# First norm and output projection of an RWKV-7 layer joined to their neighbouring programs, with a new order in the recurrence's slots

## The chip, the cores and the metric

One Trainium2 chip, 8 cores. Each core computes one of the 8 sequences of the batch, with no traffic between cores. The metric is the device time of the slowest core in microseconds (us). Times below are of one profiled execution, on its slowest core (core 6), unless a median of runs is named.

## What is computed

Two decoder layers over `x` of shape (8, 2048, 1024), float32. On one core, with T = 2048 tokens and D = 1024 channels:

```
h  = rms_norm(x, norm_g[0,0])
h  = rwkv7_time_mix(h)            # projections, decays, a recurrence over all tokens,
                                  # group norm, gate, then  @ w_o
x  = x + rms_norm(h, norm_g[0,1])
h  = conv_ffn(rms_norm(x, norm_g[0,2]))   # up (1024 -> 5632), width-3 causal conv, gelu gate, down
x  = x + rms_norm(h, norm_g[0,3])
k, v = shared_kv(x)
h  = sliding_window_attention(rms_norm(x, norm_g[1,0]), k, v)
x  = x + rms_norm(h, norm_g[1,1])
x  = x + rms_norm(conv_ffn(rms_norm(x, norm_g[1,2])), norm_g[1,3])
```

`rwkv7_time_mix` blends each token with the one before it (six blends with weights `mu`), projects to r, k, v and low-rank decay, rate and gate, and carries a 64x64 state per head from token to token. The kernel computes that recurrence in chunks of 64 tokens.

## The kernel before

**Layout.** Channels lie on the 128 partitions, in 8 chunks; tokens lie along the free axis, in 4 groups of 512 (`tg`). All SBUF tiles are cut from one `arena` at fixed offsets, so parts of the program reuse each other's space. `xT` holds x in float32, `hT` the normalised x in bf16 (later overwritten in place by the recurrence's output, then called `zT`).

**Programs.** The kernel is a sequence of blocks. In each, every engine has its own hand-written instruction list with semaphore waits (`w.wait_ge`), and between blocks all engines meet. An instruction list is strictly in order: an instruction that waits holds up everything behind it on its engine. The blocks are:

1. `setup` (L135): two loads (`cst`, `par`) on SP, and VectorE (DVE) casts of the constants.
2. `prenorm` (L163): SP loads x in four DMAs of 2 MB (L160). Per token group, ScalarE (ACT) squares 8 chunks (L189), TensorE (PE) sums them over channels with a matrix of ones (L200), ACT takes the root (L192), DVE the reciprocal (L208) and then 8 scaled products into `hT` (L211).
3. `lora_weights` (L276): GpSimd (POOL) loads the low-rank weights (L282 to L288) and scales them by `mu` (L293, L294).
4. `rwkv` (L301): the recurrence, below.
5. `rwkv_out` (L1018), with `PostNorm` (L218): POOL loads `w_o` (L1029), SP loads x again. Per token group, PE makes 8 outputs of 8 matmuls each (L237), DVE copies each out of PSUM (L249), ACT squares it (L263), PE sums (L242), ACT takes the root (L266), DVE the reciprocal (L251), POOL multiplies by it (L273), and DVE multiplies by the gain and adds to x (L255).
6. `tail` (L1050): both ConvFFNs and the attention. It begins with the norm of the first ConvFFN for token groups 0 and 1: squares (L1388 on ACT, L1780 on POOL), sums (L1159), Ln and Exp in place of root and reciprocal (L1397, L1399), scaled products (L1549). Then `layer(0)`: 44 up-projections for tokens 0 to 1023 (L1174), each followed by ACT's bias (L1406), two DVE convolution taps (L1556, L1558) and a halo copy (L1560), gelu (L1411) and the gate product on POOL (L1724); then 8 down-projections (L1188), and the same again for tokens 1024 to 2047. The squares, sums and products of token groups 2 and 3 stand between these.

**The recurrence's slots.** `rwkv` works on 32 units; a unit is one chunk of 128 channels (two heads) over 512 tokens. Each engine's list is a loop over 35 slots. In slot `u`, the engines prepare unit v = u+1 (projections and decays), build and invert the chunk matrices of unit u, and take four of the sequential state steps `s` for the pair of units before. The order within a slot is written by hand, per engine; it is the one thing that the slot's length depends on besides the instructions. The steps named below:

- preparing v: `logits` (PE L429, L430), `rates` (ACT L685 to L688), `scan` (DVE L806, L808), `key` and `receptance` projections (PE L406; DVE L816, L840, L843), `decays` (ACT L705, L706), `products` (POOL, four: L947, L950, L954, L956), `key_scale` (DVE L834, which makes `bt`), `value` projection (PE L406, ACT L712), `bonus` (PE L482; DVE L850, L854), `value_tokens` and `key_tokens` (PE L488, L498; ACT L723, L727);
- matrices of u: `matrices_b` (PE L511, L515; DVE L859, L861), `matrices_k` (PE L523; DVE L865), then five `power` (PE L538, L539; ACT L733, L735) and five `inverse` (PE L550; DVE `factor`, L875);
- a state step: `step_w` (PE L569, L570; ACT L739), `step_u` (PE L577; ACT L744), `step_s` (PE L585, L586; DVE L883, L887; POOL L973), `step_y` (PE L595 to L597). DVE's `step_s(s)` waits for POOL's `step_s(s-1)`;
- the group norm of finished outputs: ACT `output` (L750, L751), PE `variance` (L603) and `output_scale` (L458), DVE L892 and `normalise` (L897), POOL `variance` (L961 to L966) and `output` (L983, L988).

After every eighth unit the next group's blends are made (`mixed`, DVE L790 and L799) and its low-rank projections (`hidden`, PE L418 and L420).

The order of the first part of a slot on DVE and on POOL, before:

```
# DVE (L900 on)                            # POOL (L998 on)
matrices_b(u); variance(u-3)               weights(u+2); one(u); variance(u-3)
matrices_k(u); scan(v); key(v)             output(u-3)
normalise(u-3); step_s(s)                  step_s(s); products(v)
factor(u,2); key_norm(v); factor(u,3)      step_s(s+1); step_s(s+2)
receptance(v); step_s(s+1); key_scale(v)   chunk_decay(v); step_s(s+3)
```

Of the kernel before, what the change touches and what calls it, by code (L numbers as in the profile page):

```python
# [14 lines left out]
NPAR = 544  # L15
# [6 lines left out]
ASZ = 201664  # L22

# [14 lines left out]
class KB:  # L38
    def __init__(self, nc, es, dram):
# [9 lines left out]
        self.xT = self.f32(OFF_X, 8 * T).rearrange("p (c t) -> p c t", c=8)  # L49
# [85 lines left out]
def setup(k):  # L135
    d = k.d
    d_cst, v_set = k.sem("d_cst"), k.sem("v_set")

    def sp(e, w):
        e.dma_start(out=k.cst[:], in_=d["cst"][:, :]).then_inc(d_cst, 16)  # L140
        e.dma_start(out=k.par[:, 0:NPAR], in_=d["par"][:, :]).then_inc(d_cst, 16)

    def dve(e, w):
        w.wait_ge(d_cst, 32)
        e.tensor_copy(k.cstb[:], k.cst[:])
        e.tensor_scalar(k.par[:, NPAR:NPAR + 48], k.par[:, 64:112], -1.0, 1.0, ALU.mult, ALU.add)
        e.tensor_scalar(k.par[:, NPAR + 48:NPAR + 64], k.par[:, 112:128], 0.5, None, ALU.mult)
        e.tensor_scalar(k.par[:, NPAR + 64:NPAR + 72], k.par[:, 136:144], -2.0, 2.0, ALU.mult, ALU.add)
        e.tensor_scalar(k.par[:, NPAR + 72:NPAR + 80], k.par[:, 144:152], 0.5, None, ALU.mult)
        e.tensor_scalar(k.par[:, NPAR + 80:NPAR + 88], k.par[:, 152:160], 8.0, None, ALU.mult).then_inc(v_set, 1)  # L150
        w.wait_ge(v_set, 1)

    k.run(sp=sp, dve=dve)


def load_x(k, e, w, d_x, free):

    for tg in range(4):
        free(tg)
        e.dma_start(out=k.xT[:, :, tg * 512:(tg + 1) * 512], in_=k.d["x"][tg, :, :, :]).then_inc(d_x[tg], 16)  # L160


def prenorm(k, gvec, tmp_off, inst, load=False):  # L163
    k.wreset(tmp_off)
    sq = k.walloc(8 * 512, BF16).rearrange("p (c t) -> p c t", c=8)
    t1 = k.walloc(512, F32)
    rstd = k.walloc(512, F32)
    a_sq, p_ss, a_rt, v_rs, v_h, g_h0 = (k.sem(n) for n in ("a_sq", "p_ss", "a_rt", "v_rs", "v_h", "g_h0"))

    def pool(e, w):  # L170
        for c in range(8):
            ins = e.memset(k.hT[:, c, 0:1], 0.0)
        ins.then_inc(g_h0, 1)
        w.wait_ge(g_h0, inst + 1)

    d_x = [k.sem("d_x%d" % i) for i in range(4)]

    def sp(e, w):
        load_x(k, e, w, d_x, lambda tg: None)

    def act(e, w):
        for tg in range(4):
            g = 4 * inst + tg
            if load:
                w.wait_ge(d_x[tg], 16)
            for c in range(8):
                if g > 0:
                    w.wait_ge(p_ss, 8 * (g - 1) + c + 1)
                e.activation(sq[:, c, :], k.xT[:, c, tg * 512:(tg + 1) * 512], AF.Square).then_inc(a_sq, 1)  # L189
            w.wait_ge(p_ss, 8 * g + 8)  # L190
            w.wait_ge(v_rs, g)
            e.activation(t1, k.bank(7), AF.Sqrt, bias=k.eps_rms, scale=1.0 / D).then_inc(a_rt, 1)  # L192

    def pe(e, w):
        for tg in range(4):
            g = 4 * inst + tg
            w.wait_ge(a_rt, g)
            for c in range(8):
                w.wait_ge(a_sq, 8 * g + c + 1)
                e.matmul(k.bank(7), k.onesb, sq[:, c, :], start=c == 0, stop=c == 7).then_inc(p_ss, 1)  # L200

    def dve(e, w):
        for tg in range(4):
            g = 4 * inst + tg
            w.wait_ge(a_rt, g + 1)
            if load:
                w.wait_ge(d_x[tg], 16)
            e.reciprocal(rstd, t1).then_inc(v_rs, 1)  # L208
            w.wait_ge(v_rs, g + 1)
            for c in range(8):  # L210
                e.scalar_tensor_tensor(k.hT[:, c, 1 + tg * 512: 1 + (tg + 1) * 512], k.xT[:, c, tg * 512:(tg + 1) * 512],  # L211
                                       k.pcol(gvec, c), rstd, ALU.mult, ALU.mult).then_inc(v_h, 1)
            w.wait_ge(v_h, 8 * g + 8)

    k.run(pe=pe, act=act, dve=dve, pool=pool, sp=sp if load else None)


class PostNorm:  # L218


    def __init__(self, k, off, gvec, inst):
        k.wreset(off)
        self.k, self.gvec, self.inst = k, gvec, inst
        self.o = k.walloc(8 * 512, F32).rearrange("p (c t) -> p c t", c=8)
        self.sq = k.walloc(8 * 512, BF16).rearrange("p (c t) -> p c t", c=8)
        self.t = k.walloc(512, F32)
        self.r = k.walloc(512, F32)
        self.p_pr, self.v_po, self.a_ps, self.p_ps, self.a_pt, self.v_pr, self.g_pm, self.v_px = (
            k.sem(n) for n in ("p_pr", "v_po", "a_ps", "p_ps", "a_pt", "v_pr", "g_pm", "v_px"))

    def pe(self, e, w, wo, src, tg):
        k, P = self.k, self.inst * 4 + tg
        for oc in range(8):
            if 8 * P + oc >= 4:
                w.wait_ge(self.v_po, 8 * P + oc - 3)
            for kk in range(8):
# [1712 lines left out]
```

## Time and profile before

| what | us |
|---|---|
| median of 3 runs (lowest, highest) | 2704.09 (2596.8, 2824.95) |
| the profiled execution's own time | 2601.17 |
| its span, first to last instruction, slowest core | 2599.6 |
| spans of the 8 cores | 2576.5 to 2599.6 |
| busy: PE, DVE, ACT, POOL | 2029.0, 1643.2, 1110.4, 1044.2 |

The time outside the span is 1.6 us. A busy share is the mean over stages with different limits, so the rows below are taken by stage. In a timeline row the numbers are the start, the length, the engine and line, what is written and read, how many instructions were merged, and in brackets how long the engine was idle before it and what ended that.

### The profile page before, as it was taken

To read this page: it belongs to the slowest core of one execution; us is meant where nothing else is said; L and a number is where in the kernel's file an instruction comes from. 1 tells how busy PE (TensorE), PEld (TensorE's weight loads), DVE (VectorE), ACT (ScalarE), POOL (GpSimd) and SP (SyncE) were. 2 spreads that over 40 slices of the span, in tenths; PEclk is the share of its full clock that TensorE was granted. 3 is DMA by queue.
4 is the path that set the end of the run, shared out by engine and by line. 5 is a ranking of instruction groups with operands and counts; after the bars stand their busy time and mean duration, and the time that the engine had idled before them with its cause. 6 is when DMAs were issued, how large, how long until landed. Compare 5 with 4: busy or idle time off the path is not lost.

```text
span 2599.6 us, 61634 instructions; the slowest of 8 cores (2576.5 to 2599.6 us)
## 1 busy us (share of the span) xinstructions
PE 2029.0 (78%) x23556; PEld 1085.1 (42%) x23840; DVE 1643.2 (63%) x2279; ACT 1110.4 (43%) x1723; POOL 1044.2 (40%) x1052
## 2 busy tenths in 40 slices
PE   2477777777777776264899999996888799999994
PEld 0145445545554555121344444443444344444441
DVE  5466766676667665166677188348577677619824
ACT  3155455545554554011554155323446555324411
POOL 0334345434544453234444065253243264308514
PEclk8689888988988987587899999998999899999997
DMA  4312021202111210320444446511001043446542
GB/s 144 47 36 39 14 39 27 39 14 39 27 27 26 39 27 3 61 102 0 69 74 74 72 74 120 120 33 33 1 1 18 1 70 65 73 73 112 100 79 79
DMA packets 55279, 136.15 MB, mean 52 GB/s; under 512 B 8112, under 2 KB 8112, under 8 KB 54736
## 3 DMA queue, kind: packets, MB, share of 16 engines
q0 software_dynamic: 38320, 99.76, 23.3%
q1 hardware_dynamic: 16672, 32.43, 3.7%
q8 instruction: 196, 3.21, 0.5%
q14 instruction: 91, 0.75, 0.1%
HBM read 223.53 MB, written 8.39 MB: 89 GB/s over the span
## 4 chain that ended last, share of the span: by engine, by line
PE 40%; DVE 4%; issue 3%; ACT 3%; DMA 1%; POOL 1%; DVEq 0%; ACTq 0%; POOLq 0%
PE pp L1174 19%; PE pp L1188 12%; PE pp L1271 2%; PE pp L1251 2%; DMA arena<-w_down 1%; ACT arena L1461 1%; DVE arena L1582 1%; PE pp L1305 1%; DVE arena L1549 1%; PE pp L1291 1%; DVE arena L1588 1%; PE pp L1159 1%; PE pp L1222 1%; POOL arena L1724 1%; DVE arena L1604 1%
## 5 line engine op out<-in xcount | busy, mean ns | idle before, releaser
L1174 PE MATMUL pp<-arena 128*128 128x512 bf16 x2761 | 611.6, 381 | 14.4 <-DVE arena L1549 6.5
L1174 PEld LDWEIGHTS pp<-arena 128*128 128x128 bf16 x2816 | 275.4, 98 | 348.9 <-issue 22.7
L1724 POOL TENSOR_TENSOR arena<-arena 128x1024 bf16<-128x1024 f32 x88 | 220.3, 2503 | 245.8 <-DVE arena L1560 118.9
L1188 PE MATMUL pp<-arena 128*128 128x512 bf16 x1380 | 309.9, 382 | 7.6 <-DMA arena<-w_down 6.1
L1406 ACT ACTIVATE arena<-pp,par_sb 128x1024 f32<-128x1024 f32 x176 | 211.3, 1202 | 240.9 <-PE pp L1174 234.4
L1556 DVE SCALAR_TENSOR_TENSOR arena<-pp,par_sb,arena 128x1023 f32<-128x1023 f32 x176 | 225.2, 1280 | 110.5 <-ACT arena L1406 109.9
L406 PE MATMUL pp<-arena 128*128 128x512 bf16 x645 | 212.5, 436 | 65.9 <-DVE arena L799 32.9
L1558 DVE SCALAR_TENSOR_TENSOR arena<-pp,par_sb,arena 128x1022 f32<-128x1022 f32 x176 | 225.6, 1282 | 18.7 <-DVE arena L1556 0.5
L1188 PEld LDWEIGHTS pp<-arena 128*128 128x128 bf16 x1408 | 138.2, 98 | 175.4 <-issue 11.9
L1577 DVE COPY arena<-pp 128x512 f32<-128x512 f32 x64 | 41.2, 686 | 256.5 <-PE pp L1188 256.5
L973 POOL TENSOR_TENSOR arena<-arena 128x128 f32<-128x128 f32 x128 | 52.8, 413 | 352.1 <-DVE arena L883 352.1
L875 DVE TENSOR_TENSOR arena<-pp,arena 128x512 bf16<-128x512 f32 x160 | 110.4, 690 | 123.8 <-PE pp L550 123.5
L733 ACT ACTIVATE arena<-pp 128x1024 bf16<-128x1024 f32 x128 | 130.7, 1021 | 78.9 <-PE pp L539 76.0
L1417 ACT ACTIVATE arena<-arena 128x512 bf16<-128x512 f32 x64 | 39.3, 629 | 272.2 <-DVE arena L1577 272.2
L1461 ACT ACTIVATE arena<-pp,arena 128x256 bf16<-128x256 f32 x256 | 100.4, 476 | 116.7 <-DVE arena L1604 116.7
L1701 POOL DMA_DIRECT2D arena<-w_up x176 | 99.4, 567 | 104.0 <-PE pp L1174 47.2
L739 ACT ACTIVATE arena<-pp 128x128 bf16<-128x128 f32 x128 | 35.0, 274 | 199.6 <-PE pp L570 199.2
L887 DVE TENSOR_TENSOR arena<-arena 128x128 bf16<-128x128 f32 x128 | 104.5, 817 | 22.2 <-DVE arena L883 22.2
L237 PE MATMUL pp<-arena 128*128 128x512 bf16 x250 | 64.9, 421 | 67.6 <-DVE arena L249 37.7
L539 PE MATMUL pp<-arena 64*64 64x64 bf16 x2560 | 108.3, 202 | 7.6 <-issue 7.5
L1411 ACT ACTIVATE arena<-arena 128x1024 f32<-128x1024 f32 x88 | 92.5, 1051 | 47.1 <-DVE arena L1563 28.7
L1604 DVE TENSOR_REDUCE arena<-pp 128x4 f32<-128x1024 f32 x64 | 78.2, 1221 | 43.8 <-PE pp L1296 43.6
(230 smaller groups left out, 4292.2 us busy)
## 6 DMA issues: line engine op xcount, KB each, us to landing
arena<-w_up POOLq DMA_DIRECT2D x176, 256.0 KB, 4.7
arena<-w_rkv POOLq DMA_DIRECT2D x32, 768.0 KB, 6.7
arena<-w_down POOLq DMA_DIRECT2D x32, 704.0 KB, 7.2
arena<-x SPq DMA_DIRECT2D x8, 2048.0 KB, 23.5
y<-arena SPq DMA_DIRECT2D x32, 256.0 KB, 3.0
arena<-w_q SPq DMA_DIRECT2D x16, 256.0 KB, 3.7
arena<-w_o_rwkv POOLq DMA_DIRECT2D x1, 2048.0 KB, 21.3
arena<-w_kv SPq DMA_DIRECT2D x8, 256.0 KB, 5.9
```

Of the source, the lines that this page charges most:

```text
L406: ins = e.matmul(k.bank(bk), wr[v % 2][:, i, kk, :], mix[i][:, kk, :], start=kk == 0, stop=kk == 7)
L539: ins = e.matmul(AB[hs[h], 512 + n * 64:512 + (n + 1) * 64], X[hs[h], n, :], XT[hs[h], n, :], start=True, stop=True)
L733: e.activation(XX[s % 2].rearrange("p x n s -> p (x n s)"), AB[:, :], AF.Copy).then_inc(a_X, 1)
L875: e.tensor_tensor(out, eight(BC), Tp[s % 2], ALU.add).then_inc(v_T, 1)
L887: e.tensor_tensor(Sb[(n + 1) % 2][:, c:c + 2, :], St, pcs[:, q % 3, :, n:n + 1].to_broadcast([128, 2, 64]), ALU.mult).then_inc(v_Sb, 1)
L1174: ins = e.matmul(pair(hf, n)[:, g * 512:(g + 1) * 512], wup[slot(n)][:, kk, :], hF[hf][:, kk, g * 512:(g + 1) * 512], start=kk == 0, stop= ...
L1188: ins = e.matmul(down_bank(hf, oc, g), wdn[oc % 2][:, kk, :], G[:, kk, g * 512:(g + 1) * 512], start=kk == 0, stop=kk == 21)
L1406: e.activation(cv[n % 4], pair(hf, n), AF.Identity, bias=cb(l, ch), scale=cw(l, 2, ch)).then_inc(a_cv, 1)
L1461: ins = e.activation(Pb[i % 2][:, hh, :], S[i % 2][:, hh * 256:(hh + 1) * 256], AF.Exp, bias=nm[i % 4][:, hh:hh + 1])
L1556: e.scalar_tensor_tensor(C[:, 1:1024], ps[:, 0:1023], cw(l, 1, ch), C[:, 1:1024], ALU.mult, ALU.add).then_inc(v_c1, 1)
L1558: e.scalar_tensor_tensor(C[:, 2:1024], ps[:, 0:1022], cw(l, 0, ch), C[:, 2:1024], ALU.mult, ALU.add)
L1724: e.tensor_tensor(G[:, i, :], cv[b], cv[b + 1], ALU.mult).then_inc(g_G, 1)
```

## The change

- **Head.** `setup`, `prenorm` and `lora_weights` are no longer blocks of their own; their work opens the block of `rwkv`. SP issues the four x loads right behind `cst` and `par`. The norm uses Ln and Exp on ACT in place of root (ACT) and reciprocal (DVE). POOL issues the three wide low-rank loads first, the rest and the scaling after the first token group is normalised. For the first token group, the differences that the blends need are made on POOL, not on DVE.
- **x layout.** `xT` is stored token group by token group, so each 2 MB load writes 16 KB in one run per partition, where it wrote 8 runs of 2 KB.
- **Slots.** The order within a slot is rewritten on PE, DVE and POOL, and a little on ACT.
- **Output projection.** `rwkv_out` and `PostNorm` are gone. `w_o` is loaded by POOL in slot 31, into space that the blends no longer need. The 32 outputs are made at the start of `tail`, all 256 matmuls in one run on PE, with the copies out of PSUM shared between DVE (even) and ACT (odd), and with the squares, sums, products and updates, and the next norm's squares and products, placed between them some outputs later. The product and update of the last token group (`z_norm(3)`, `z_update(3)`) are placed in the first ten up-projections of `layer(0)`; the norm of token groups 2 and 3 is moved from up-projections 0 to 35 to 10 to 43.
- **Space.** The tail's regions `RG` and `R` change places.

The core of the diff:

```diff
+    # rwkv, SP
+        e.dma_start(out=k.cst[:], in_=d["cst"][:, :]).then_inc(d_cst, 16)
+        e.dma_start(out=k.par[:, 0:NPAR], in_=d["par"][:, :]).then_inc(d_cst, 16)
+        load_x(k, e, w, d_x, lambda tg: None)
     # rwkv, PE
+        for tg in range(4):
+            norm_stat(tg)
         hidden(0, 0)
         for u in SLOTS:
+            if a: logits(v)
             if b: matrices_b(u)
-            if a: logits(v)
+            if u >= 3: variance(u - 3)
             if a: key(v, 0)
-            if u >= 3: variance(u - 3)
             if ch: step_w(s)
             if a: key(v, 1)
             if a: key(v, 2)
+            if b: matrices_k(u)
             if a: key(v, 3)
-            if b: matrices_k(u)
-            if ch: step_u(s)
             if a: receptance(v, 0)
             if a: receptance(v, 1)
+            if ch: step_u(s)
+            if a: key_norm(v)
             if ch: step_s(s)
...
             if a: value(v, 0)
             if a: value(v, 1)
-            if ch: step_u(s + 2)
             if a: value(v, 2)
+            if b: power(u, 5)
+            if ch: step_s(s + 2)
             if b: inverse(u, 5)
-            if b: power(u, 5)
+            if a: value(v, 3)
             if ch: step_y(s + 2)
-            if ch: step_s(s + 2)
-            if a: value(v, 3)
             if a: bonus(v)
     # rwkv, ACT: the first norm
+        for tg in range(4):
+            for c in range(8):
+                norm_square(tg, c)
+            norm_rstd(tg)
+        w.wait_ge(v_h, 32)
         hidden(0)
     # rwkv, DVE
+        constants()
+        for tg in range(4):
+            for c in range(8):
+                normed(tg, c)
         mixed(0)
...
             if u >= 3: variance(u - 3)
+            if a: scan(v)
             if b: matrices_k(u)
-            if a: scan(v)
             if a: key(v)
+            if ch: step_s(s)
             if u >= 3: normalise(u - 3)
-            if ch: step_s(s)
+            if a: key_norm(v)
             if b: factor(u, 2)
-            if a: key_norm(v)
-            if b: factor(u, 3)
             if a: receptance(v)
             if ch: step_s(s + 1)
+            if b: factor(u, 3)
             if a: key_scale(v)
     # rwkv, POOL
-            if u + 2 < NU: weights(u + 2)
             if b: one(u)
             if u >= 3: variance(u - 3)
-            if u >= 3: output(u - 3)
+            if u + 2 < NU: weights(u + 2)
+            if u == NU - 1: out_weights()
             if ch: step_s(s)
             if a: products(v)
+            if u >= 3: output(u - 3)
             if ch: step_s(s + 1)
             if ch: step_s(s + 2)
+            if ch: step_s(s + 3)
             if a: chunk_decay(v)
-            if ch: step_s(s + 3)
     # tail, PE
+        for q in range(32):
+            z_out(q)
+            if q >= 3: z_stat(q - 3)
+            if q == 23: pre_stat(0, 0)
+        z_stat(29)
+        z_stat(30)
         pre_stat(0, 1)
+        z_stat(31)
     # tail, ACT
+        for q in range(32):
+            if q % 2 == 1: z_copy(q)
+            z_square(q)
+            if q in (10, 18, 26): z_rstd(q // 8 - 1)
+            if 13 <= q < 21: pre_square(0, 0, q - 13)
+            if q == 25: pre_rstd(0, 0)
+            if q >= 24: pre_square(0, 1, q - 24)
         pre_rstd(0, 1)
+        z_rstd(3)
     # tail, DVE
+        for q in range(32):
+            if q % 2 == 0: z_copy(q)
+            if 12 <= q < 20: z_update(0, q - 12)
+            if 22 <= q < 30: z_update(1, q - 22)
+            if q >= 26: scaled(0, 0, q - 26)
+        for c in range(6, 8):
+            scaled(0, 0, c)
+        for oc in range(3):
+            z_update(2, oc)
+        for c in range(8):
+            scaled(0, 1, c)
+        for oc in range(3, 8):
+            z_update(2, oc)
     # tail, POOL, after five loads of w_up
+        for tg in range(3):
+            for oc in range(8):
+                z_norm(tg, oc)
```

## Rows read from the trace of the kernel before

**Rows 1.** The chain of waits, its first long piece: us from start, length, what.

```profile
1236.69 3.52 PE pp L1159 x7
```

**Rows 2.** Busy time by stage: length, then PE, PEld, DVE, ACT, POOL, clock.

```profile
0.00:109.00 109.00, 29.99 (x81) 8.59 (x82) 57.54 (x75) 26.94 (x45) 16.85 (x32) 0.74 0.45 111
109.00:1080.00 971.00, 701.43 (x16529) 464.82 (x16686) 642.59 (x1057) 487.11 (x848) 423.37 (x510) 0.87 0.15 27
1080.00:1256.00 176.00, 81.56 (x305) 32.59 (x312) 97.79 (x84) 32.08 (x50) 61.92 (x47) 0.71 0.27 72
1256.00:2600.00 1344.00, 1215.99 (x6641) 579.08 (x6760) 845.33 (x1066) 564.31 (x780) 542.04 (x463) 0.96 0.36 63
```

**Rows 3.** Timeline of the head, 0 to 140 us, all engines.

```profile
8.82 14.10 SPq L160 DMA_DIRECT2D arena<-x  x4
20.56 1.28 ACT L189 ACT_TABLE_LOAD   x1 [20.56 <-DMA arena<-x]
27.80 3.35 DVE L208 RECIPROCAL arena<-arena 128x512 f32<-128x512 f32 x1 [19.33 <-ACT arena L192]
33.38 4.27 ACT L189 ACTIVATE arena<-arena 128x512 bf16<-128x512 f32 x8 [0.24 <-DMA arena<-x]
58.53 5.39 DVE L211 SCALAR_TENSOR_TENSOR arena<-arena,par_sb 128x512 bf16<-128x512 f32 x8
102.19 2.07 DVE L799 SCALAR_TENSOR_TENSOR arena<-arena,par_sb 128x512 bf16<-128x512 f32 x3
109.30 4.81 PE L406 MATMUL pp<-arena 128*128 128x512 bf16 x12 [7.45 <-DVE arena L799]
```

**Rows 4.** One line, `scan`: ns min/median/max, first and last start.

```profile
L806 DVE TENSOR_TENSOR_SCAN arena<-arena x32: 1214/1214/1220, 109.0 to 990.8; 128x512 f32<-128x512 bf16 x32
```

**Rows 5.** Timeline of one slot, by engine, 640 to 669 us.

```profile
641.44 1.02 ACT L727 ACTIVATE arena<-pp 128x1024 bf16<-128x1024 bf16 x1 [0.73 <-PE pp L498]
644.69 1.15 ACT L688 ACTIVATE arena<-arena,cst_sb 128x1024 f32<-128x1024 f32 x1
646.16 1.23 DVE L865 TENSOR_TENSOR arena<-pp,cstb_sb 128x1024 bf16<-128x1024 f32 x1 [1.65 <-PE pp L523]
650.01 0.71 ACT L706 ACTIVATE arena<-arena,cst_sb 128x512 f32<-128x512 f32 x1
650.76 1.15 POOL L983 TENSOR_TENSOR arena<-arena 128x512 f32<-128x512 f32 x1 [2.26 <-DVE arena L897]
653.64 1.17 POOL L947 TENSOR_TENSOR arena<-arena 128x512 bf16<-128x512 f32 x1
657.44 1.25 POOL L956 TENSOR_TENSOR arena<-arena 128x512 f32<-128x512 f32 x1
657.44 1.40 DVE L887 TENSOR_TENSOR arena<-arena 128x128 bf16<-128x128 f32 x1 [0.17 <-DVE arena L883]
664.57 0.52 DVE L887 TENSOR_TENSOR arena<-arena 128x128 bf16<-128x128 f32 x1 [0.17 <-DVE arena L883]
667.89 1.02 ACT L727 ACTIVATE arena<-pp 128x1024 bf16<-128x1024 bf16 x1 [0.65 <-PE pp L498]
```

**Rows 6.** DVE's timeline in the last slots, which hold state steps alone.

```profile
1038.90 0.69 DVE L897 TENSOR_TENSOR arena<-pp,arena 128x512 f32<-128x512 f32 x1 [3.97 <-PE pp L458]
```

**Rows 7.** Timeline from the recurrence's end to the first up-projections, all engines.

```profile
1078.26 1.26 POOL L988 TENSOR_TENSOR arena<-arena 128x512 bf16<-128x512 f32 x1
1105.63 4.79 PE L237 MATMUL pp<-arena 128*128 128x512 bf16 x11 [29.68 <-DMA arena<-w_o_rwkv]
...
1154.27 7.08 PE L237 MATMUL pp<-arena 128*128 128x512 bf16 x31
1160.30 12.35 DVE L255 SCALAR_TENSOR_TENSOR arena<-arena,par_sb 128x512 f32<-128x512 f32 x8 [1.58 <-POOL arena L273]
1242.32 13.94 DVE L1549 SCALAR_TENSOR_TENSOR arena<-arena,par_sb 128x512 bf16<-128x512 f32 x16 [8.04 <-ACT arena L1399]
1256.40 31.46 PE L1174 MATMUL pp<-arena 128*128 128x512 bf16 x134 [1.73 <-DVE arena L1549]
```

More of the change, by code:

```diff
@@ L22 @@
 ASZ = 201664
+OFF_WO = OFF_H + 61440
 class Waits:
@@ L159, in load_x @@
         free(tg)
[L160 to L215, printed above, removed]
@@ L996, in pool @@
         w.wait_ge(g_S0, 2)
-        weights(0)
+        for kk in range(2, 8):
+            first_delta(kk)
         for u in SLOTS:
@@ L1080, in tail @@
     hx = k.f32(RF + 768, 44)
+    zT = k.zT
+    wz = k.bf(OFF_WO, 8 * 1024).rearrange("p (k f) -> p k f", k=8)
+    RZ = OFF_H + 32832
+    z2 = [RW + 10240] + [RZ + 2048 * i for i in range(5)] + [RS, RS + 2048]
+    yo = [[k.f32(a + 2048 * c, 512) for c in range(8)] for a in (RO, RC)] + [[k.f32(a, 512) for a in z2]]
+    yo.append(yo[0])
+    zsq = [k.bf(RR + 1024 * i, 512) for i in range(2)]
+    zr = k.f32(RR + 2048, 512)
     wq = k.bf(R[0], 8 * 1024).rearrange("p (k f) -> p k f", k=8)
@@ L1327, in turn_o, with z_out, z_stat @@
             ins.then_inc(p_oT, 1)
+        def z_out(q):
+            tg, oc = q // 8, q % 8
+            w.wait_ge(d_wo, 16)
+            if q >= 4:
+                w.wait_ge(v_zc if q % 2 == 0 else a_zc, q // 2 - 1)
+            for kk in range(8):
+                ins = e.matmul(k.bank(q % 4), wz[:, kk, oc * 128:(oc + 1) * 128], zT[:, kk, tg * 512:(tg + 1) * 512],
+                               start=kk == 0, stop=kk == 7)
+            ins.then_inc(p_zo, 1)
+        def z_stat(q):
+            tg, oc = q // 8, q % 8
+            w.wait_ge(a_zl, tg - 1)
+            w.wait_ge(a_zq, q + 1)
+            e.matmul(k.bank(4 + tg % 2), k.onesb, zsq[q % 2], start=oc == 0, stop=oc == 7).then_inc(p_zs, 1)
         def layer(l):
-            n0 = 10 * l
+            n0 = 10
             for hf in range(2):
@@ L1641, in layer @@
                     if l == 0 and hf == 1 and oc == 5: att_scaled(0)
[L1643 to L1645 removed]
+        for q in range(32):
[7 more added lines that the diff above has]
+            z_update(2, oc)
+        for c in range(8):
+            scaled(0, 1, c)
+        for oc in range(3, 8):
+            z_update(2, oc)
         layer(0)
@@ L1850, in build @@
         k = KB(nc, es, dram)
-        setup(k)
-        prenorm(k, 0, OFF_W, 0, load=True)
+        for i in range(4):
+            k.sem("d_x%d" % i)
+        k.sem("d_wo")
         before = list(k.sems)
```

364 lines of the change are left out of this document (192 added, 172 removed).

## The prediction, made before the change was run

> **What bounds the kernel now.** I read the chain of waits first, and it serves only the end of the run: it reaches back no further than 1236.7 us [rows 1], the first sums of the tail. Everything that this change touches lies before that, so I went on to the busy times by stage [rows 2]. The reader is to see four stages with different limits. From 1256 us on PE is busy 1216 of 1344 us: the matmuls are the bound there, and little of the change reaches it. In the recurrence, 109 to 1080 us, PE is busy 701 of 971 us and DVE 643: no engine is full, so the length is that of a chain that passes from engine to engine. In the head (0 to 109 us) PE is busy 30 us, DVE 58; in the stretch from the recurrence to the first up-projections (1080 to 1256 us) PE is busy 82 of 176 us, DVE 98, at a granted clock of 0.71. These two are chains with the engines taking turns; they are where time can be had for no work saved. The timelines of the two stretches and of one slot then give the chains themselves.
>
> **Head.** Today: x is asked for at 8.82 us, after the constants' block, and its first 2 MB are there at 20.56 [rows 3], 11.7 us later. The third group is there at 33.38, so 2 MB take 6.4 us. The norm of the four groups then runs squares, root, reciprocal (3.35 us), eight products (5.39 us), and its last products run from 58.53 to 63.9. The low-rank block stands alone from 64 to 87 us, then DVE makes differences and blends, eight times 2.07 us of blends and eight differences, until the first projection at 109.30.
>
> After the change SP asks for x at about 2 us, behind two small loads; with the same 11.7 us the first group is there at 13.6. The four groups then cost ACT 4.27 us of squares, about 0.8 us for the sum to arrive, and two passes of 0.65 us (Ln, Exp): 6.5 us each, which is the pace at which x comes in (6.4). Last scale factor: 13.6 + 4 x 6.5 = 39.6. DVE's eight products, 5.4: 45.0. Without reciprocals DVE has slack in each group (5.4 of 6.5), and the four DMAs and six products of the low-rank part run on POOL beside this; PE's low-rank projections start after the fourth sum and end well before the blends. Blends: 8 x 2.07 = 16.6, and 2 us because POOL makes the third difference only after its memsets and a weight load that wait for the whole norm. First projection at 63.6 instead of 109.3: 45 us gained. Bounds: if x comes no earlier than 20.56, 38; if x comes faster through its longer runs, 50.
>
> DVE now blends while POOL takes differences. In one slot DVE's L887 took 0.52 us with POOL idle and 1.40 us beside POOL's L956 [rows 5]. The Trainium skill, SBUF — State Buffer, "Who interferes with whom", says that a VectorE instruction with two SBUF inputs and a GpSimd instruction that reads SBUF wait for each other's whole length; the 1.40 us agree with it. By that rule six of the eight blends could each wait for one difference of about 1.25 us, the head would lose 7.5 us more, and the sum below would be 2444 instead of 2436.
>
> **Slots.** The 32 scans start from 109.0 to 990.8 us [rows 4]: 31 periods. Three of them hold a new group's blends and differences as well, some 22 us each (8 x 2.07 and eight differences); the other 28 are (881.8 - 66) / 31 = 26.3 us, and the slot in rows 5 is 667.89 - 641.44 = 26.45. Its chain: key tokens copied (641.44); ACT's rates, ending 645.84; the scan of 1.21 us [rows 4], which on DVE stands behind the product L865 (ends 647.39); decays, ending 650.72; POOL's four products, which begin only at 653.64, because POOL was in `output` from 650.76 (1.15 us and a second pass); products end 658.69; DVE's state step, stretched to 1.40 us, ends 658.84; then key scale, value projection, bonus, key tokens, and at 667.89 the next copy: 9.05 us.
>
> In the new order: (a) the scan starts with the rates, 1.4 us earlier, but L865 (1.23 us) then goes behind scan and mask, 1.4 us later, and with it the first `power` and its copy, which on ACT stand ahead of the decays: decays 1.4 us later, at 652.1. (b) `output` is behind the products, so these begin at 652.2, 1.4 us earlier than today, and end at 657.2. (c) On DVE a factor step (about 0.7 us) now stands ahead of the key scale: of the 1.4 us, 0.7 remain. (d) Between the value matmuls on PE a `step_u` and a `step_y` are moved away: 0.6 us. Together 1.3 us a slot. The bounds: with `output` wholly off the path and the decays not late, 653.64 - 650.72 = 2.9 us gained; with only the lateness of (a) left, 1.4 us lost. I take 1.0 us, below my own sum since several waits meet within half a microsecond: 28 x 1.0 = 28 us.
>
> At the end, the two slots that hold state steps alone lose time to `normalise`: DVE is idle 3.97 us for it [rows 6], with a state step queued behind. In the new order the step goes first; of the 3.97 I take 2.5, twice: 5 us.
>
> **Output projection.** Today the recurrence's last POOL instruction ends at 1079.5 and the first output matmul starts at 1105.63, released by `w_o` [rows 7]. The change issues `w_o` in slot 31, some 70 us before the end. The four groups follow each other at about 31 us, since PE stands still while POOL and DVE multiply and update in step: 12.35 us for eight [rows 7]. Then comes the tail's first norm, and the up-projections run in earnest from 1256.40.
>
> After: the engines still meet between the programs, as they do today until `w_o` is issued, 4.3 us after the last instruction: start at 1083.8. PE: 256 output matmuls and 40 of the sums (32, and 8 of the next norm) at 7.08 / 31 = 0.228 us: 67.5 us; the first 11 took 4.79 us, 0.435 each, so some 16 at that rate add 3.3: 70.8. The other engines fit beside it. DVE: 16 copies of 0.7, 16 updates of 1.54 (12.35 / 8), 14 scaled products of 0.87 (13.94 / 16): 48 us. POOL: 24 products of 1.54, 37 us. ACT: 64 passes of about 0.63 and the Ln and Exp: 45 us. After the last output: copy, two squares, sums, Ln, Exp, eight scaled products (0.6 + 1.3 + 0.4 + 1.3 + 7.0 = 10.6 us). Then five updates of the third group stand on DVE ahead of the first convolution, and eight of the fourth in the next ten up-projections, where DVE has little room: 5 us. So the up-projections reach today's state of 1256.4 at 1083.8 + 70.8 + 10.6 + 5 = 1170.2: 86 us gained. The x that the updates need is asked for at the start and used from the twelfth output on, some 24 us later; the first group took 11.7 us. Bounds: 60 us, if the 1.54 us updates and the scaled products are all serial with PE for half their length; 95, if nothing is lost behind the last output. From there on the layer is as before; the later regions change places without a change in who waits for whom.
>
> **The sum.** The profiled execution took 2601.2 us, span 2599.6. 2601.2 - 45 - 28 - 5 - 86 = 2437; I predict 2436 us. This is on the profile's own scale, which lies within 0.2% of the lowest of the three runs (2596.8) and 4% under their median (2704). A measurement of this kernel can tell about 2%, 52 us, from no change.
>
> **Rivals.**
> 1. *The new slot order loses what the scan's early start costs* (the 1.4 us of (a), with nothing regained): 2436 + 28 x 2.4 = 2503. For it: four engines meet in the slot, and L865 feeds the whole chain of matrix powers. Against it: POOL's 2.9 us between decays and products is plainly idle time of the chain. Chance 0.17.
> 2. *The output stage runs at the pace of updates, not of PE*: half of DVE's 48 us comes on top, 2460. For it: 1.54 us per update [rows 7] against 1.95 us of PE per output. Against it: four PSUM banks in turn and updates placed twelve outputs behind. Chance 0.06.
> 3. *The change doesn't hide the load*: `w_o` or the second x is late again, as at 1105.63; 22 us back, 2458. Against it: 70 us of lead. Chance 0.02.
> 4. *Slower than before*: POOL's state update of step s+1 now stands behind products and `output`, and DVE's step s+2 waits for it. I work out that `output` ends at 659.8 and the update at 660.2; DVE's step s+2 has its second half at 664.57 today, and from there to the slot's end are 3.3 us. So it costs nothing until `output` is some 3 us later, and from there microsecond for microsecond. If `output` had to wait for its `normalise` until after the bonus, about 666.9, it would end at 669.5 and the slot would be 6.7 us longer: 2436 + 28 x 6.7 = 2624. It decides from a slot of 31.3 us on (165 / 28 = 5.9 us more than I forecast). Against it: `normalise` is also moved little (behind one state step). Chance 0.03.
>
> **How the numbers follow.** The forecast has 0.72. The range takes the slot's bounds: 28 x 1.9 us less, 2383; 28 x 2.4 us more and 7 us for a later x, 2510. Rivals 1 to 3 lie inside; rival 4 and a sum of misses lie outside. Faster by over 2% (under 2549): all but rival 4 and a little, 0.95; within 2%: 0.02; slower by over 2%: 0.03.
>
> **What would show it.** First projection at about 64 us. Scans about 25.3 us apart, POOL's products starting within 0.3 us of the decays, `output` behind them. First output matmul 4 to 5 us after the recurrence's last instruction, without a wait for `w_o`; 256 output matmuls in about 71 us at full clock; the second up-projection group about 87 us after. Wrong would be: scans 27 us or more apart, PE idle between outputs, or DVE's blends at 3 us per chunk in the head.

## The result, and the profile after

The changed kernel is faster: 0.954 of the time before, 95% interval 0.952 to 0.957. Its profiled execution took 2479.4 us (span 2477.9) where that of before took 2601.2, so 121.8 us went, and I had forecast 165. The times below are each kernel's lowest (before 2595.8, after 2476.1), since some runs were lengthened by a die at a lower clock; the ratios leave those out.

First the busy times by stage after the change, with the columns of [rows 2].

```profile
0.00:77.00 77.00, 28.98 (x81) 8.28 (x82) 50.76 (x62) 29.46 (x49) 29.75 (x40) 0.75 0.59 148
77.00:1045.00 968.00, 700.17 (x16560) 463.77 (x16686) 589.61 (x1057) 489.59 (x848) 421.22 (x511) 0.87 0.16 30
1045.00:1135.00 90.00, 70.47 (x306) 31.02 (x314) 53.38 (x52) 44.53 (x77) 46.04 (x35) 0.90 0.36 111
1135.00:2478.00 1343.00, 1214.94 (x6641) 578.65 (x6758) 854.87 (x1078) 564.62 (x780) 548.02 (x467) 0.96 0.35 64
```

Against [rows 2] the first and third stage are shorter, while the recurrence has the same PE work in all but the same time. By the marks that the prediction set:

| stretch | before, us | after, us | forecast | measured |
|---|---|---|---|---|
| start to first projection | 109.3 | 77.8 | -45 | -31.5 |
| first to last scan | 881.8 | 881.5 | -28 | -0.3 |
| the rest of the recurrence | 88.4 | 85.8 | -5 | -2.6 |
| last POOL instruction to the up-projections' second group | 176.9 | 89.6 | -86 | -87.3 |
| the rest of the tail | 1343.2 | 1343.3 | 0 | +0.1 |

The output stage came as forecast, the head gave two thirds, the slots gave nothing. The timeline of the head after the change, the answer to [rows 3] (start, length, engine, line):

```profile
1.96 2.78 SPq L140 DMA_DIRECT2D arena<-x  x4
15.58 1.28 ACT L628 ACT_TABLE_LOAD   x1 [15.58 <-DMA arena<-x]
42.43 1.04 POOL L929 TENSOR_TENSOR arena<-arena,par_sb 128x512 bf16<-128x512 bf16 x1 [10.84 <-DMA arena<-g]
43.67 13.26 DVE L806 SCALAR_TENSOR_TENSOR arena<-arena,par_sb 128x512 bf16<-128x512 f32 x8 [1.36 <-ACT arena L636]
50.06 2.77 POOL L930 TENSOR_TENSOR arena<-arena,par_sb 128x1280 bf16<-128x1280 bf16 x1
56.85 20.68 DVE L694 SCALAR_TENSOR_TENSOR arena<-arena,par_sb 128x512 bf16<-128x512 f32 x24
77.78 2.72 PE L265 MATMUL pp<-arena 128*128 128x512 bf16 x6 [11.31 <-DVE arena L694]
```

x is there 2 us later than I had it, a table load stands ahead of the squares as it did before, and DVE's last eight products take 13.26 us instead of 5.39 [rows 3], beside POOL's scaling of the low-rank weights, which waited until 42.4 us for the last of its raw weights. The blends take 20.68 instead of 16.6 + 2.

The scans answer to [rows 4]; with the three slots that blend taken out, the ordinary slot has 26.5 us where it had 26.3.

```profile
L701 DVE TENSOR_TENSOR_SCAN arena<-arena x32: 1208/1224/1845, 77.5 to 958.9; 128x512 f32<-128x512 bf16 x32
```

A slot of the changed kernel, the answer to [rows 5], from its timeline:

```profile
644.62 0.65 POOL L843 DMA_DIRECT2D arena<-w_rkv  x1 [0.29 <-issue]
647.61 0.71 ACT L578 ACTIVATE arena<-arena,cst_sb 128x512 f32<-128x512 f32 x1
648.46 1.17 POOL L868 TENSOR_TENSOR arena<-arena 128x512 bf16<-128x512 f32 x1 [2.05 <-ACT arena L578]
649.93 0.22 PE L401 MATMUL pp<-arena 64*64 64x64 bf16 x2
653.04 0.22 PE L400 MATMUL pp<-arena 64*64 64x64 bf16 x2 [2.89 <-issue]
653.44 1.16 POOL L904 TENSOR_TENSOR arena<-arena 128x512 f32<-128x512 f32 x1
655.60 0.29 DVE L778 TENSOR_TENSOR arena<-pp,arena 128x128 f32<-128x128 f32 x1 [3.87 <-PE pp L448]
656.88 0.68 DVE L729 TENSOR_TENSOR arena<-pp,arena 128x512 bf16<-128x512 f32 x1
```

POOL does what the prediction said: the products (L868) start 0.14 us behind the decays (L578) and end at 653.5, with `output` (L904) behind them. But PE stops at 650.15 in the middle of the third `power` and goes on at 653.04, and no engine holds it: the idle time is put down to "issue", which means that PE waited for nothing that the profile shows. All that stands behind it in PE's list is late: DVE waits 3.87 us for PE's next state step (L778), and behind that the key scale (L729), whose products have been there since 653.5, runs at 656.88.

At the output projection (answer to [rows 7]) nothing waits for `w_o`. The first matmul starts 5.2 us after POOL's last instruction (1045.07), and PE is busy without a gap for 64.4 us instead of the forecast 70.8. From the last output matmul (1114.6) to the second up-projection group it takes 20.0 us instead of 10.6:

```profile
1050.24 6.02 PE L1278 MATMUL pp<-arena 128*128 128x512 bf16 x21 [9.09 <-PEq L104]
1124.98 6.29 POOL L1787 TENSOR_TENSOR arena<-arena 128x512 f32<-128x512 f32 x4
1125.07 9.40 DVE L1545 SCALAR_TENSOR_TENSOR arena<-arena,par_sb 128x512 bf16<-128x512 f32 x8
1134.62 1.87 PE L1116 MATMUL pp<-arena 128*128 128x512 bf16 x4 [9.43 <-DVE arena L1545]
```

### The profile page after: what moved, and what is told of

The parts are those of the page before. It is cut to its first block, busy times and chain, and to the rows that moved or that the text cites. A ratio compares the mean times of both kernels' runs of the same rounds, so it can differ in the third digit from the quotient of the medians.

```text
span 2477.9 us, 61676 instructions; the slowest of 8 cores (2455.0 to 2477.9 us)
## 1 busy us (share of the span) xinstructions
PE 2014.6 (81%) x23587; PEld 1081.7 (44%) x23840; DVE 1548.6 (62%) x2247; ACT 1128.2 (46%) x1754; POOL 1045.0 (42%) x1052
## 3 DMA queue, kind: packets, MB, share of 16 engines
q8 instruction: 196, 3.21, 0.5%
## 4 chain that ended last, share of the span: by engine, by line
PE 44%; DVE 5%; issue 3%; ACT 3%; DMA 1%; POOL 1%; DVEq 0%; ACTq 0%; POOLq 0%
PE pp L1116 20%; PE pp L1130 12%; PE pp L1213 2%; PE pp L1278 2%; PE pp L1193 2%; ACT arena L1429 1%; PE pp L1247 1%; DVE arena L1578 1%; DVE arena L1545 1%; DMA arena<-w_down 1%; PE pp L1233 1%; DVE arena L1600 1%; DVE arena L1584 1%; DVE arena L1552 1%; PE pp L1164 1%
## 5 line engine op out<-in xcount | busy, mean ns | idle before, releaser
L1116 PE MATMUL pp<-arena 128*128 128x512 bf16 x2761 | 609.8, 380 | 19.0 <-DVE arena L1545 10.9
L1116 PEld LDWEIGHTS pp<-arena 128*128 128x128 bf16 x2816 | 275.0, 98 | 352.3 <-issue 25.9
L1130 PE MATMUL pp<-arena 128*128 128x512 bf16 x1380 | 310.3, 382 | 7.3 <-DMA arena<-w_down 5.7
L265 PE MATMUL pp<-arena 128*128 128x512 bf16 x674 | 215.2, 438 | 65.1 <-DVE arena L694 33.6
L1130 PEld LDWEIGHTS pp<-arena 128*128 128x128 bf16 x1408 | 138.2, 98 | 175.4 <-issue 12.1
L770 DVE TENSOR_TENSOR arena<-pp,arena 128x512 bf16<-128x512 f32 x160 | 109.6, 685 | 84.9 <-PE pp L412 84.0
L778 DVE TENSOR_TENSOR arena<-pp,arena 128x128 f32<-128x128 f32 x128 | 37.0, 289 | 166.1 <-PE pp L448 165.4
L401 PE MATMUL pp<-arena 64*64 64x64 bf16 x2560 | 109.4, 202 | 9.4 <-issue 9.2
L265 PEld LDWEIGHTS pp<-arena 128*128 128x128 bf16 x768 | 64.5, 106 | 115.5 <-issue 76.7
L400 PE MATMUL pp<-arena 64*64 64x64 bf16 x2048 | 93.0, 200 | 26.1 <-issue 17.0
L401 PEld LDWEIGHTS pp<-arena 64*64 64x64 bf16 x2560 | 93.1, 117 | 35.4 <-issue 35.4
```

Of the source, the lines that this page charges most:

```text
L265: ins = e.matmul(k.bank(bk), wr[v % 2][:, i, kk, :], mix[i][:, kk, :], start=kk == 0, stop=kk == 7)
L401: ins = e.matmul(AB[hs[h], 512 + n * 64:512 + (n + 1) * 64], X[hs[h], n, :], XT[hs[h], n, :], start=True, stop=True)
L770: e.tensor_tensor(out, eight(BC), Tp[s % 2], ALU.add).then_inc(v_T, 1)
L1116: ins = e.matmul(pair(hf, n)[:, g * 512:(g + 1) * 512], wup[slot(n)][:, kk, :], hF[hf][:, kk, g * 512:(g + 1) * 512], start=kk == 0, stop= ...
L1130: ins = e.matmul(down_bank(hf, oc, g), wdn[oc % 2][:, kk, :], G[:, kk, g * 512:(g + 1) * 512], start=kk == 0, stop=kk == 21)
```

## The experiments

### What stops TensorE in the slot

PE's waits in 300 to 900 us in the changed kernel (line, what it waited for: total us, times, longest):

```profile
PE pp L400 <- issue: 11.6, 19, 3.1
PE pp L412 <- issue: 9.2, 6, 2.6
PE pp L401 <- issue: 7.0, 5, 1.8
PE pp L457 <- issue: 6.5, 3, 3.4
```

The same view of the kernel before:

```profile
PE pp L569 <- DVE arena L887: 49.4, 54, 2.5
PE pp L539 <- issue: 4.4, 5, 1.4
```

Summed over the timeline, PE's issue waits of 0.3 us and more are 43.5 us after the change and 13.6 before. The DMA queues tell what comes at that moment. The larger of two queues called instruction (q8) carries 196 packets and 3.21 MB in the run: 16 KB each, one for every 242 of PE's 47,427 matmuls and weight loads. They follow PE's count from stage to stage (135 for 33,246 in the recurrence, 57 for 13,399 in the last stage), so I take them to be PE's own instructions. Of the changed kernel, the windows 646 to 650.5, 650.5 to 651 and 651 to 653 us (packets, MB, share of 16 engines):

```profile
q0 software_dynamic: 110, 0.68, 84.8%
...
q0 software_dynamic: 19, 0.09, 90.0%
q8 instruction: 1, 0.02, 11.7%
...
q0 software_dynamic: 15, 0.02, 6.0%
```

and of the kernel before, 643 to 648.5 and 650.5 to 651 us:

```profile
q0 software_dynamic: 136, 0.79, 82.8%
...
q8 instruction: 1, 0.02, 12.5%
```

q0 carries the 768 KB of weights of the unit after next. Before, they are through at 648.5 and the instruction packet comes 2 us later. After, the transfer starts later, and the packet lands as it ends (0.02 MB follow). It is the same in each of the four slots that I looked at: packets in the half microseconds from 569.5, 596.0, 623.0 and 650.5 us, all at the transfer's end, and PE going on at 572.3, 598.4, 625.7 and 653.0. The change moved `weights(u + 2)` in POOL's list from the slot's head to behind `one` and `variance`. Two runs move only this line, in either kernel:

```diff
--- weights first (from the changed kernel)
+            if u + 2 < NU: weights(u + 2)
             if b: one(u)
             if u >= 3: variance(u - 3)
-            if u + 2 < NU: weights(u + 2)
--- weights late (from the kernel before)
-            if u + 2 < NU: weights(u + 2)
             if b: one(u)
             if u >= 3: variance(u - 3)
+            if u + 2 < NU: weights(u + 2)
             if u >= 3: output(u - 3)
```

> Theory F (fetch): TensorE's own instructions come in 16 KB packets over the DMA engines that also carry the 768 KB of a unit's weights. The change starts those weights some 1 to 5 us later in the slot (behind the first step on GpSimd and the variance), so that one packet a slot is caught behind them, and TensorE stands with nothing to run for 1 to 3 us inside a power step. Between 300 and 900 us its waits of 0.3 us and more put down to issue are 43.5 us after the change and 13.6 before, which is 1.3 us for each of 23 slots. With the weights back at the slot's head, and nothing else altered, these waits fall under 20 us, the scans stand 24.9 to 25.7 us apart instead of 26.3, and the time is 2440 to 2465 us (31 times 0.5 to 1.3 us less). Theory O (order): the new order waits elsewhere for as much as it saves, and TensorE's hole lies where it would have waited anyway: 2475 to 2485 us, scans 26.3 apart.

Measured: 2430.5 us, ratio 0.936 (0.927 to 0.944): 46 us less than the changed kernel and 10 below theory F's range, with issue waits of 14.0 us. These are 29.5 us less in the 600 us looked at; over the 882 us of scans that would be some 43 us (an estimate), nearly all of the 46. The scans go from 77.7 to 910.7, 48 us less; the ordinary slot has 25.0 us. PE's largest issue waits are now

```profile
PE pp L401 <- issue: 3.2, 3, 1.3
PE pp L447 <- issue: 3.2, 2, 1.9
```

> The kernel before, with the weights of unit u+2 issued behind the variance as the changed kernel has them, and nothing else. Theory F: the old order takes the same holes on TensorE; its issue waits between 300 and 900 us rise from 13.6 us to 30 or more, and the time from 2597 to 2615 to 2637 us. Theory O: the place of this DMA is of no account, 2592 to 2602 us.

Measured: 2598.8 us, ratio 0.9985 (0.995 to 1.002): a miss for F as I wrote it. An instruction packet is caught here too (658.0 to 658.5 us, in the transfer's last microsecond), and the issue waits rise to 23.6 us, less than expected. But the waits for DVE fall by more:

```profile
PE pp L569 <- DVE arena L887: 26.3, 49, 1.4
```

against 49.4 in the kernel before. I read this so: in the old order PE waits there for the state step anyway, and the hole lies in that wait; the new order had taken this slack away.

Two runs leave weights out, so that their outputs are not the layer's: one with the DMA instruction gone, one with it in place but moving 32 KB:

```diff
--- two units' weights
-            e.dma_start(out=wr[v % 2]...
+            if v < 2: e.dma_start(out=wr[v % 2]...
--- small loads
+            if v < 2:
...
+            else:
+                e.dma_start(out=wr[v % 2][:, 0, 0, :], in_=d["w_rkv"][v % 8, :, 0:128])...
```

> The changed kernel with the recurrence's projection weights loaded for the first two units alone; the other thirty loads are left out, and all units multiply by those two. Theory F: no weights, no packet behind them; issue waits between 300 and 900 us under 15 us, scans 24.9 to 25.4 us apart, 2435 to 2455 us, as fast as the weights-first kernel or a little faster. Theory O: 2470 to 2485 us, scans 26.2 to 26.4 apart.

> The changed kernel, GpSimd's list as it is, but from the third unit on each of the recurrence's weight loads moves 32 KB instead of 768 KB (the first matrix's first block; the other weights stay those of the first two units). This tells theory F from a third one that also fits the weights-first run. F (the 768 KB hold up TensorE's instruction packets): with the transfer all but gone, and the instruction still behind the variance, the time is that of the run without loads, 2420 to 2440 us, issue waits between 300 and 900 us under 15 us. Theory P (GpSimd's own 0.9 us for the DMA instruction, which stands ahead of step_s and the products, is what the change paid): 2470 to 2485 us.

Measured: 2417.0 us (ratio 0.931, 0.924 to 0.939) and 2418.4 us (0.931, 0.928 to 0.933), both below what F had, with issue waits of 8.5 and 8.0 us. The second kernel's DMA instruction takes its 0.65 us on POOL as ever, at the changed kernel's place. So it is the transfer, not POOL's time, and theories O and P are out. Nor did the transfer stretch the engines' instructions: with 32 KB the recurrence has PE 699, DVE 600, ACT 489 and POOL 423 us busy, against 700, 590, 490 and 421 in the changed kernel. So the order within a slot is not all that its length depends on besides the instructions, as the description of the slots ahead of the prediction has it: here the order is the same, and the scans take 821.2 us instead of 881.5. The weights-first kernel still pays some 12 us for its transfers.

### What the order is worth

```diff
--- old order: the four slot loops of the kernel before, in the changed kernel
--- one engine's loop old (from weights first): PE; or DVE; or POOL
--- scan old (from weights first), DVE
+            if b: matrices_k(u)
             if a: scan(v)
-            if b: matrices_k(u)
--- normalise old (from weights first), DVE
+            if u >= 3: normalise(u - 3)
             if ch: step_s(s)
-            if u >= 3: normalise(u - 3)
```

> The changed kernel with the old order of the slot on all four engines (the weights thus at the slot's head too). Theory F: the old slots keep the 26.3 us that they have in the kernel before, 2474 to 2486 us, and what the weights-first kernel gains on this one is the worth of the new order by itself (forecast: 1.0 us a slot, some 30 us). Theory O: also 2474 to 2486 us, but the weights-first kernel is no faster than this one. If the old order does worse in the new surroundings, 2500 us or more.

> The weights-first kernel with TensorE's old order in a slot, all other engines new. The weights-first kernel gains 56 us of scan periods on the kernel with the old order throughout; this run and the next two say which engine's list holds it. By the prediction's sum TensorE's part is 0.6 of 1.3 us a slot (step_u and step_y out from between the value products): 2432 + 17 to 26 = 2449 to 2458 us. Rival: TensorE's order is the main part, since its list also sets when key scale and the powers are run: 2470 us or more. Rival: it is worth nothing, 2427 to 2437 us.

> The weights-first kernel with VectorE's old order in a slot (the scan behind matrices_k, normalise ahead of the state step, two factors around key_norm). By the prediction the early scan is worth nothing (1.4 us earlier for the scan, 1.4 us later for the powers), and normalise 5 us in all: 2432 to 2442 us. Rival: the early scan is what gains, 1.4 us a slot, since ScalarE's decays follow the scan and the powers' copies have slack: 2465 to 2475 us.

> The weights-first kernel with GpSimd's old order in a slot: the output's two passes ahead of step_s and of the products. By the prediction the products start 1.4 us later in each slot, of which 0.7 is left at the slot's end: 2432 + 28 times 0.7 to 1.4 = 2450 to 2470 us. Rival: the time of the output's passes is on no path, 2427 to 2437 us; rival: all 2.9 us that the products waited in the kernel before come back, 2500 us and more.

> The weights-first kernel with matrices_k ahead of the scan on VectorE, as in the kernel before; nothing else. By the prediction's step (a) the early scan is worth nothing: 2427 to 2437 us. Rival: it is worth its 1.2 to 1.4 us in every slot, since the decays, the products and so the key scale follow the scan: 2465 to 2475 us.

> The weights-first kernel with normalise ahead of the slot's first state step on VectorE, as in the kernel before; nothing else. By the prediction 5 us, in the two last slots: 2434 to 2440 us. Rival: in each slot the state step, and all steps of the recurrence behind it, wait for the output's scale from TensorE and GpSimd (variance, power, spread), 2.5 us and more a slot: 2500 us or more; then this is what made the whole old VectorE order cost 183 us.

> The weights-first kernel with both edits undone that cost most alone: GpSimd's old order (64 us) and normalise ahead of the state step (40 us). If they are two waits: 2432 + 104 = 2536 us. If they are one chain seen from two engines (GpSimd's output waits for normalise, and the next state step waits for GpSimd or for VectorE behind it), the second costs nothing on top of the first: 2490 to 2505 us.

| kernel | lowest, us | against weights first | ratio to before (95%) |
|---|---|---|---|
| all four old | 2490.6 | +60 | 0.957 (0.951 to 0.963) |
| PE old | 2438.9 | +8 | 0.939 (0.936 to 0.942) |
| DVE old | 2611.7 | +181 | 1.007 (1.003 to 1.011) |
| POOL old | 2495.8 | +65 | 0.960 (0.956 to 0.964) |
| scan old | 2420.6 | -10 | 0.932 (0.929 to 0.935) |
| normalise old | 2471.8 | +41 | 0.954 (0.945 to 0.963) |
| POOL and normalise old | 2489.2 | +59 | 0.960 (0.957 to 0.964) |

So the new order is worth 60 us against the old one in the same kernel. The old order there is 5 us above its expected range, and its scans take 889.0 us where the kernel before has 881.8; why was not tested. Against the kernel before, the new order's scans (833.1 us) gain 49 us, where 28 were forecast. POOL's old list alone costs as much as all four, above the 18 to 38 us expected; PE's costs 8 us, below the 17 to 26 expected from step (d); the single costs don't add up. Normalise alone costs 41 us, between its two expectations, and nothing more once POOL's list is old. The early scan gains nothing, as the prediction's step (a) has it, and loses nothing in the slots: the scans take 833.8 us with it undone, so the 10 us in the table lie outside that stretch. The old DVE list in the new surroundings was far off both of its expectations: in 300 to 900 us DVE waits 158.1 us for the inverses (L770 for PE L412), 39.8 in the weights-first kernel. I read that as a mismatch of two lists (the key norm stands behind a factor that PE now makes later), not as the worth of one; no run tests it.

The last two runs put single edits into the kernel before.

```diff
--- output late (from the kernel before), POOL
-            if u >= 3: output(u - 3)
             if ch: step_s(s)
             if a: products(v)
+            if u >= 3: output(u - 3)
--- normalise late (from the kernel before), DVE
-            if u >= 3: normalise(u - 3)
             if ch: step_s(s)
+            if u >= 3: normalise(u - 3)
```

> The kernel before with one edit: GpSimd's output behind step_s and the products. By the prediction's sum the products start up to 2.9 us earlier and 0.7 to 1.4 us a slot is left: 2597 - 20 to 40 = 2557 to 2577 us. By the worth that the undoing in the changed kernel showed, 2597 - 64 = 2530 to 2540 us. Rival 4 of the prediction: GpSimd's next state update stands behind products and output, the output waits for normalise, and the slots are longer: over 2610 us.

> The kernel before with one edit: normalise behind the slot's first state step on VectorE. By the prediction 5 us, in the two last slots: 2588 to 2596 us. By the worth that the undoing in the changed kernel showed: 2550 to 2565 us. If both new places are needed together, 2594 to 2602 us.

Measured: 2561.9 us (0.987, 0.986 to 0.989), 34 us less, within the range expected from the prediction's sum; and 2626.4 us (1.012, 1.009 to 1.014), 31 us more, which none of my theories had. POOL's waits in 300 to 900 us fit both in direction. In the kernel before:

```profile
POOL arena L983 <- DVE arena L897: 60.1, 20, 4.3
```

The same with normalise late:

```profile
POOL arena L983 <- DVE arena L897: 72.5, 19, 6.5
```

The weights-first kernel with POOL's old list, where these two lines have other numbers:

```profile
POOL arena L904 <- DVE arena L792: 68.7, 21, 3.9
```

This is `output` waiting for `normalise`, 3.0 us a slot in the kernel before, with the products queued behind. It grows to 3.8 with normalise late, and with `output` late, in either kernel, the row is not there. So I read it as one chain: as long as `output` stands ahead of the products, a later normalise delays the key side; once it stands behind them, normalise may give way to the state step, and then gains.

### The head and the end of the output stage

```diff
--- scaling on ScalarE (from weights first): GpSimd's six multiplications go, ScalarE gets
+        for lo, hi, i in ((0, 64, 1), (64, 128, 4), (128, 288, 5)):
+            for kk in range(8):
+                e.activation(la[:, kk, lo:hi], raw[:, kk, lo:hi], AF.Copy, scale=...)
+                ins = e.activation(lb[:, kk, lo:hi], raw[:, kk, lo:hi], AF.Copy, scale=...)
--- and the tail's edit, DVE
-        for oc in range(3):
-            z_update(2, oc)
         for c in range(8):
             scaled(0, 1, c)
-        for oc in range(3, 8):
+        for oc in range(8):
             z_update(2, oc)
```

> The weights-first kernel with the six GpSimd multiplications that fold the mixing factors into the low-rank weights given to ScalarE (48 passes with a scale per partition, at the same place in the head). Theory C: the last group's eight products on VectorE take 13.26 us instead of 5.4 because GpSimd's multiplications run beside them, and each holds the other up. With ScalarE in their place the eight take 5.4 to 6.5 us, the first recurrence projection starts 5 to 8 us earlier (69.5 to 72.5 instead of 77.7 us) and the run takes 2424 to 2428 us. Rival: VectorE's products are slow there for another reason (the transfers, the first group's buffers): 13 us again, projection at 77 to 78 us, 2430 to 2434 us. Rival: ScalarE's 48 passes take over 20 us and the low-rank projections are late: projection no earlier than 76 us.

Measured: 2421.8 us (median 2425.1; ratio 0.932, 0.929 to 0.934), 9 us less than the weights-first kernel and 2 under theory C's range. Its head, from the timeline:

```profile
39.50 10.88 DVE L814 SCALAR_TENSOR_TENSOR arena<-arena,par_sb 128x512 bf16<-128x512 f32 x16
50.29 4.06 DVE L702 SCALAR_TENSOR_TENSOR arena<-arena,par_sb 128x512 bf16<-128x512 f32 x6
55.35 15.84 DVE L702 SCALAR_TENSOR_TENSOR arena<-arena,par_sb 128x512 bf16<-128x512 f32 x18 [1.00 <-POOL arena L936]
71.65 2.76 PE L265 MATMUL pp<-arena 128*128 128x512 bf16 x12
```

The products take 0.68 us each without POOL beside them, where they took 1.66, and the first projection starts 6.1 us earlier, both as theory C has it. The blends show it again: the first six, for the most part ahead of POOL's differences, take 0.68 us each, the others 0.88 beside them.

> The kernel with weights first and the low-rank scaling on ScalarE, and one more edit behind the output projection: VectorE makes the eight scaled products of the second group ahead of the third group's updates. GpSimd's load of the sixth up-projection block waits for those updates, and with it the fourth group's normalisation, which today runs beside the scaled products (9.40 us for eight instead of 5.4). Theory C (the two engines hold each other up): from the last output matmul to the second up-projection group 13 to 16 us instead of 20, the run 4 to 7 us shorter than the one with the scaling on ScalarE alone, 2418 to 2421 us. Rival: the load and the fourth group's updates are late by as much, 2424 to 2427 us.

> The fastest kernel so far (weights first, low-rank scaling on ScalarE, scaled products ahead of the third group's updates: 2412 us undisturbed) with matrices_k ahead of the scan, as in the kernel before, which alone took 7 us off the weights-first kernel. If that gain is of the order: 2400 to 2408 us. If it was the spread between builds: 2409 to 2416 us.

Measured: 2412.4 us (0.929, 0.924 to 0.934), 9 us less than with the scaling alone where 4 to 7 were expected, though the intervals meet; and with the scan old 2410.7 us (0.928, 0.926 to 0.930), which is no difference. The end of the output stage is 14.1 us (1050.7 to 1064.8) instead of 20.0, as theory C has it. Its timeline there: twelve scaled products in one run, 0.97 us each, the first of them still beside POOL's third group, where the eight above took 1.18; and PE waits 3.54 us for the second group, not 9.43:

```profile
1053.02 11.59 DVE L1545 SCALAR_TENSOR_TENSOR arena<-arena,par_sb 128x512 bf16<-128x512 f32 x12
1064.76 1.86 PE L1116 MATMUL pp<-arena 128*128 128x512 bf16 x4 [3.54 <-DVE arena L1545]
```

Both are faster than either kernel of the study: some 64 us under the changed kernel.

## Why the prediction was wrong

- *Direction: right. Output stage: right in its sum by luck.* 86 us forecast, 87.3 measured, by errors that cancel: PE 6.4 us shorter, the end behind it 9.4 us longer (POOL's normalisations beside DVE's scaled products, and three updates in their way), and the five microseconds for updates in the first layer not spent. Rivals 2 and 3 did not come: no gap between the outputs, no wait for `w_o`.
- *Slots: the step that failed.* 28 us were forecast and 0.3 measured. Of POOL's list, steps (a) to (d) name `output`, but not the weights' DMA, three lines above it: I costed a moved instruction at nothing by not naming it. That line cost 46 us, shown by moving it alone, and the new order's gain of 49 us went into it. It is not rival 1, though the time lies nearer to that rival: the early scan loses nothing in the slots (833.1 us of scans with it, 833.8 without).
- *Sizes within the slot.* (b), products ahead of `output`, was right in kind: alone in the kernel before it gives 34 us, 1.2 us a slot, inside the 20 to 40 us expected. In the weights-first kernel POOL's new list is worth 65 us, 2.1 a slot, where my sum kept 0.7 of (b) and (c) together. (d) was too large: PE's list is worth 8 us, 0.3 a slot, not 0.6. Normalise behind the state step gains in every slot there (41 us when undone, 32 of them between the first and last scan); I had counted it in the last two slots alone, 5 us, where 2.6 were measured. Without the hole the ordinary slot has 25.0 us, 1.3 less than before where I took 1.0, and the three that blend are shorter by 3.6 each.
- *Head: 31.5 of 45.* x came 2.0 us later and the table load took 1.3 ahead of the squares; the last group's products lost 7.9 us beside the scaling on POOL, shown by taking it to ScalarE; the blends lost 2. I had said that the six low-rank products run beside this, at no cost. The prediction had weighed such a conflict for the blends alone, at 7.5 us, and left it out of its sum. The Trainium skill, SBUF — State Buffer, "Who interferes with whom", has a VectorE instruction with two SBUF inputs contend with a GpSimd instruction that reads SBUF. The trace agrees with it, more for the products (1.66 us each against 0.68) than for the blends (0.86). One reading in the prediction was wrong: it took 0.52 us for L887's time with POOL idle, but POOL ran its own state step just then (0.40 us from 664.54); the shortest L887 in that kernel took 0.29 us.
- *Rival 4* did not come: `output` waited for nothing, as its place behind the products gives normalise the time.
- *What stays open.* Why weights late costs nothing in the kernel before is read from its waits, not shown by a run of its own; and no run tells how much of the last 12 us of the weights-first kernel is instruction packets. That the packet's lateness is what holds PE is read from where packets and gaps fall; the runs show that the transfer does it.

## What to carry to other kernels

When an order is changed, list every instruction that crosses another, the DMA issues first: this one is 0.65 us on its engine, is needed a slot later, and cost more than the rest of the slot order was forecast to gain. A PE gap "to issue" in the middle of a run of equal matmuls is to be looked for in the DMA queues before any order of work is blamed. And an edit's worth depends on its neighbours: normalise late was 31 us of loss in one kernel and 41 us of gain in the other.

## What the runs showed of the hardware

TensorE's own instructions, by their count, came in 16 KB packets over the DMA engines that move the data, about four in a slot of 26.5 us. In the four slots looked at, one of them landed at the end of a transfer of 768 KB, and PE went on some 2 to 3 us behind it; with 32 KB moved in its place PE's issue waits fell from 43.5 to 8.0 us. The Trainium skill, Runtime: NRT & Kernel Launch, "Instruction fetch mechanics", has the refill in 16 KiB blocks over the sequencer's own DMA queue, and calls its cost mostly hidden. The 196 packets of 16 KB agree with it; the cost was not hidden here, 2.89 us in the slot shown.
